# The recurrence one tile ahead of attention, values split over two iterations, eleven slab buffers at the end

## What was changed

Tiles of `xr` are made in the order 1, 2, 3, 4 and 5, 6, 7 in the iterations 1 to 6, so that iteration 7 has none. Of each quarter of the values two pairs are made at the end of iterations 2, 4 and 6 and two at the start of the next. Each iteration from 2 to 7 has one chunk, and iteration 1 has two. Five tiles of the recurrence path serve as slab buffers once its last state is made. `wr` and `wa` run one after the other, GpSimd makes 4 of their low parts where it made 6, the recurrent branch is multiplied by its merge gate before `wa` ends, and the product with `w_out` goes by halves of the contraction.

```diff
-FILL1 = {1: ("ga", 1), 3: ("q", 1), 5: ("ma", 1)}
-FILL2 = {0: ("ga", 0), 1: ("gr", 1), 2: ("v", 1), 3: ("ma", 0), 4: ("v", 2), 5: ("mr", 0), 6: ("v", 3), 7: ("mr", 1)}
+FILL1 = {1: ("ma", 0), 2: ("ga", 1), 6: ("mr", 0)}
+FILL2 = {0: ("ga", 0), 1: ("gr", 1), 3: ("q", 1), 5: ("ma", 1)}
+VALUES = {2: 1, 4: 2, 6: 3}
+XR = {1: 1, 2: 2, 3: 3, 4: 4, 5: 6, 6: 7}
...
-    jobs += [("wr", k, 1) for k in range(KT - 1)] + [("wa", k, 1) for k in range(KT - 1)]
-    jobs += [("wr", KT - 1, 1), ("wa", KT - 1, 1)]
+    jobs += [("mr", 1, 4), ("k", CT - 1, 1)]
+    jobs += [(name, k, 1) for name in ("wr", "wa") for k in range(KT)]
...
-POOL_LO = POOL_LO_START + [FIRST[job] for job in (("wr", 3), ("wr", 5), ("wa", 1), ("wa", 3), ("wa", 5), ("wr", KT - 1))]
+POOL_LO = POOL_LO_START + [FIRST[job] for job in (("wr", 3), ("wr", 6), ("wa", 1), ("wa", 4))]
...
+LATE = [FIRST["k", CT - 1]] + [FIRST["wr", kt] for kt in range(4)]
...
+        late_raw = [xpad[:, 0:D], xc[:, :], xc_hi_f[:, :], xc_lo_f[:, :], i_t[:, :]]
...
+                    if n in LATE:
+                        sy.wait_ge(s_ur, CT)
+                    elif previous is not None:
+                        sy.wait_ge(s_used, previous + 1)
... TensorE, iterations 1 to 6
+                    if i - 1 in VALUES:
+                        v = VALUES[i - 1]
+                        values(v, 2)
+                        if i == 5:
+                            gates(5, 1)
+                            values(v, 3)
+                            scores(a)
+                        else:
+                            scores(a)
+                            values(v, 3)
+                        tile_part("xr", j, ps_a, 0, KT // 2)
...
                     turn_probs(b)
+                    if i == 4:
+                        gates(4, 0)
                     tile_part("k", i, ps_b, KT // 2, KT)
                     pv(b)
...
+                    elif i == 4:
+                        gates(4, 1)
+                        pe.wait_ge(s_osum, 2 * i)
+                        tile_part("xr", 5, ps_a, 0, KT)
+                        values(q, 0)
+                        values(q, 1)
+                        gates(5, 0)
... TensorE, iteration 7 and after
-                tile_part("xr", i, ps_a, 0, KT)
+                values(3, 2)
                 scores(a)
+                values(3, 3)
...
-                branch("wa", 4, KT - 1, ps_b, ua_hi, gate_a)
-                branch("wr", KT - 1, KT, ps_a, ur_hi, gate_r)
-                branch("wa", KT - 1, KT, ps_b, ua_hi, gate_a)
+                branch("wa", 5, KT, ps_b, ua_hi, gate_a)
...
-                for b in range(2):
+                pe.wait_ge(s_yam, 1)
+                for half_kt, b in ((0, 0), (0, 1), (1, 0), (1, 1)):
... VectorE, after iteration 7
-                lo_until(LAST["wa", 4])
-                scan_input(CT - 1)
-                lo_until(LAST["wa", 5])
-                recurrence(CT - 1)
-                states_gated(CT - 1)
```

More of the change, by code:

```diff
@@ L83 @@
 N_GATE = {c: n + 1 for n, c in enumerate([c for c in CHUNKS if c[0] in ("ga", "gr")])}
-W_OUT_AFTER = [FIRST[job] for job in (("wr", 5), ("wa", 0), ("wr", 7), ("wa", 7))]
+W_OUT_AFTER = [FIRST["wa", kt] for kt in (2, 3, 4, 6)]
 SLAB_AFTER = [0, 1, 1]
@@ L90, with slots @@
 POOL_LO_START = [3, 4]
-POOL_LO = POOL_LO_START + [FIRST[job] for job in (("wr", 3), ("wr", 5), ("wa", 1), ("wa", 3), ("wa", 5), ("wr", KT - 1))]
-W_OUT_HI = [0, 2, 1, 3]
-W_OUT_EARLY = 2
+POOL_LO = POOL_LO_START + [FIRST[job] for job in (("wr", 3), ("wr", 6), ("wa", 1), ("wa", 4))]
+W_OUT_HI = [0, 1, 2, 3]
 RING_LO, RING_HI = 6, 5
+LATE = [FIRST["k", CT - 1]] + [FIRST["wr", kt] for kt in range(4)]
+def slots():
+    slot, held, freed = {}, {}, []
+    for n in range(RING):
+        if n < RING_LO:
+            slot[n] = n, None
+        elif n in LATE:
+            slot[n] = RING_LO + LATE.index(n), None
+        else:
+            first = min(held, key=held.get)
+            slot[n] = first, held.pop(first)
+        held[slot[n][0]] = n
+    return slot
+SLOT = slots()
+NTH = {n: sum(SLOT[m][0] == SLOT[n][0] for m in range(n + 1)) for n in SLOT}
 V0_TILES, V0_COLS = 3, 2 * P + HEADS
@@ L196, in build @@
         s_wohi, s_wolo = sem("w_out_hi"), sem("w_out_lo")
-        w_in_sem = [sem(f"slab_in_{n}") for n in range(RING_LO)]
+        w_in_sem = [sem(f"slab_in_{n}") for n in range(RING_LO + len(LATE))]
         s_whi, s_wlo, s_wlo_pool, s_used = sem("w_hi_ready"), sem("w_lo_ready"), sem("w_lo_pool_ready"), sem("slab_used")
@@ L380, in _, with mask_rows, gated_input @@
-                for m in POOL_LO[len(POOL_LO_START):]:
+                def mask_rows(i):
+                    pool.wait_ge(s_s, 2 * i)
+                    for h in range(2):
+                        r0 = HD * (1 - h)
+                        pool.dma_start(k_lo[r0:r0 + 3, h, :].bitcast(f32), c_d[:, 2 * i + h, :]).then_inc(s_crow, 16)
+                def gated_input(j):
+                    pool.wait_ge(s_i, j + 1)
+                    nc.gpsimd.tensor_tensor(i_t[:, :], i_t[:, :], xc[:, :], ALU.mult).then_inc(s_ix, 1)
+                    pool.wait_ge(s_ix, 2 * j + 1)
+                    nc.gpsimd.tensor_tensor(i_t[:, :], i_t[:, :], valid_b[:, :], ALU.mult).then_inc(s_ix, 1)
@@ new lines, in _ @@
+                gate_weights(0)
+                pool.wait_ge(s_fact, 3)
+                pool.wait_ge(s_fdve, 2)
+                nc.gpsimd.tensor_tensor(f_1, f_1, f_0, ALU.subtract).then_inc(s_logf, 1)
+                pool.wait_ge(s_logf, 1)
+                nc.gpsimd.tensor_tensor(f_1, f_1, valid_b[0:HEADS, :], ALU.mult).then_inc(s_logf, 1)
+                pool.wait_ge(s_chi, 1)
+                pool.dma_start(c_d[0], f_hi.bitcast(f32)).then_inc(s_c_out, 16)
+                keys_other_half(0)
@@ new lines, in _ @@
+                pool.wait_ge(s_clo, 1)
+                pool.dma_start(c_d[1], f_lo.bitcast(f32)).then_inc(s_c_out, 16)
+                gated_input(0)
+                for i in range(1, CT - 1):
+                    if i < 5:
+                        gate_weights(i)
+                    else:
+                        if i == 5:
+                            gated_input(5)
+                        gate_weights(i + 1)
+                    mask_rows(i)
+                    if i == 4:
+                        gate_weights(5)
+                    keys_other_half(i)
+                    gated_input(XR[i])
@@ L381, in _ @@
+                mask_rows(CT - 1)
+                slab_lo(POOL_LO[len(POOL_LO_START)])
+                keys_other_half(CT - 1)
+                for m in POOL_LO[len(POOL_LO_START) + 1:]:
                     slab_lo(m)
@@ L606, in _ @@
                 for i in range(1, CT - 1):
[L607 to L613, removed]
+                    a, b, j = 2 * i - 2, 2 * i - 1, XR[i]
+                    f1, f2, q = FILL1.get(i), FILL2.get(i), VALUES.get(i)
+                    if i - 1 in VALUES:
+                        v = VALUES[i - 1]
+                        values_hi(v, 2)
+                        if i == 5:
+                            gates_rest(5)
+                        else:
+                            exp_row(a)
+                        values_hi(v, 3)
+                        hi_until(LAST["v", v] + 4)
+                        if i == 5:
+                            exp_row(a)
+                        hi_until(LAST["v", v] + 5)
+                    else:
+                        hi_until(FIRST["xr", j])
+                        if i > 1:
+                            gates_rest(XR[i - 1])
+                        exp_row(a)
+                        hi_until(FIRST["xr", j] + 1)
+                    if i == 4:
+                        split_q(1)
                     probs_hi(a)
                     exp_row(b)
-                    conv_first(i)
+                    conv_first(j)
                     pv_half(a)
                     probs_hi(b)
-                    hi_until(FIRST["xr", i] + RING_HI - 1)
-                    conv_hi(i)
+                    hi_until(FIRST["xr", j] + RING_HI - 1)
+                    conv_hi(j)
                     queries_one(i)
-                    after(("xr", i))
+                    if i == 4:
+                        gate_r_sigmoid(4)
+                    after(("xr", j))
                     keys_hi(i)
@@ L625, in _ @@
                     after(("k", i))
-                    if f1:
+                    if i == 1:
+                        hi_until(LAST[f1] + 4)
+                        silu(FILL2[0])
+                        gate_r_sigmoid(1)
+                        after(f1)
+                        merge_sigmoid(f1)
+                        hi_until(LAST[f2] + 3)
+                        stage_chunk(f2)
+                    elif i == 4:
+                        gates_rest(4)
+                        conv_first(5)
+                        after(("xr", 5))
+                        values_hi(q, 0)
+                        conv_hi(5)
+                        values_hi(q, 1)
```

(173 more changed lines are left out.)

298 lines of the change are left out of this document (131 added, 167 removed).

## What the kernel has to compute

```python
h = rms_norm(x, pre_norm_w)
z = h @ w_in + b_in                                  # (1024, 1024) @ (1024, 9232)
q, k, v, f_logit, gate_a, x_r, gate_r, mg_a, mg_r = split_columns(z)
y_a = forgetting_attention(q, k, v, log_sigmoid(f_logit))        # 16 heads of 64
y_a = (y_a * silu(gate_a)) @ w_branch_a
xc = causal_depthwise_conv(x_r, conv_w, conv_b)                  # 4 taps
r, i = sigmoid(blocks(xc, rg_wa) + rg_ba), sigmoid(blocks(xc, rg_wx) + rg_bx)
y_r = rg_lru(xc, r, i, rg_lambda)                                # h_t = a_t h_{t-1} + u_t
y_r = (y_r * silu(gate_r)) @ w_branch_r
m = sigmoid(mg_a) * y_a + sigmoid(mg_r) * y_r
x = x + rms_norm(m @ w_out, post_norm_w)
```

## The kernel as it stood

| quantity | before |
|---|---|
| median of 3 runs | 521.01 us (519.0 to 523.93) |
| the profiled execution, and its span | 514.36 us, 512.4 us |
| PE / DVE / ACT / POOL busy | 463.0 / 353.8 / 304.9 / 94.6 us |
| PE busy in 0:40, 80:120, 240:280, 320:360 us | 29.37, 34.18, 37.42, 36.95 us of 40 |
| PE busy in 440:470, 470:490, 490:512.4 us | 23.63, 9.77, 15.08 us |
| DVE busy in the same three | 28.34, 17.28, 11.07 us |
| granted clock in the same three | 1.00, 0.74, 0.81 |
| DMA share in the same three | 0.86, 0.34, 0.07 |
| PE's waits in 430:512.4, line L1413, for the low part of a `wr` slab (DVE) | 5.0 us in 3 waits |
| the same line, for the merge bias of the last chunk | 1.7 us in 1 wait |
| the same line, for the low part of the last state tile | 0.9 us in 1 wait |

### One profiled run, no edit

One profiled execution on the slowest core, in us unless ns is written; L12 is line 12 of the kernel. 1 busy time (PEld: TensorE's weight loads), 2 busy tenths in 40 slices (PEclk: granted clock), 3 DMA queues, 4 the chain that ended last, 5 costly groups with the idle time before them and its releaser, 6 DMA issues. The chain is left out here.

```text
span 512.4 us, 6356 instructions; the slowest of 8 cores (503.5 to 512.4 us)
## 1 busy us (share of the span) xinstructions
PE 463.0 (90%) x2460; PEld 390.1 (76%) x2460; DVE 353.8 (69%) x432; ACT 304.9 (59%) x379; POOL 94.6 (18%) x89
## 2 busy tenths in 40 slices
PE   4899997799989999998999999979999999588565
PEld 2789885678768899886789998857899988466454
DVE  4667677859938954296599444873993567899782
ACT  4475456946894865175848532857486238876621
POOL 2004040410023004000310220004003101636000
PEclk9999999899999999999899999998999999999679
DMA  8902529631761112108412121192120213987201
GB/s 204 334 10 53 186 75 278 178 97 44 183 228 49 43 41 70 62 6 248 158 48 57 28 89 43 44 293 79 44 80 4 89 41 88 311 282 298 90 0 42
DMA packets 17468, 58.87 MB, mean 115 GB/s; under 512 B 2749, under 2 KB 2749, under 8 KB 17438
## 3 DMA queue, kind: packets, MB, share of 16 engines
q1 hardware_dynamic: 14482, 51.98, 31.9%
q0 software_dynamic: 2800, 6.40, 5.1%
q10 hardware_dynamic: 156, 0.08, 0.1%
HBM read 53.87 MB, written 0.72 MB: 107 GB/s over the span
## 5 line engine op out<-in xcount | busy, mean ns | idle before, releaser
L745 DVE TENSOR_TENSOR w_lo<-w_lo_f,w_hi 128x1024 fp32r<-128x1024 f32 (+2 forms) x73 | 93.0, 1294 | 24.7 <-ACT w_hi L394 24.4
L394 ACT ACTIVATE w_hi<-w_lo_f 128x1024 fp32r<-128x1024 f32 (+2 forms) x81 | 82.3, 1046 | 21.5 <-DMA w_lo_f<-in_slabs 20.9
L1216 PE MATMUL ps_x<-w_lo,h_hi 128*128 128x256 f32 x192 | 54.3, 283 | 0.0
L1217 PE MATMUL ps_x<-w_hi,h_lo 128*128 128x256 f32 x192 | 54.3, 283 | 0.0
L1215 PE MATMUL ps_x<-w_hi,h_hi 128*128 128x256 f32 x192 | 54.3, 283 | 0.0
L1152 PE MATMUL ps_a<-h_hi,w_hi 128*128 128x512 f32 x128 | 40.7, 400 | 3.3 <-DVE w_lo L745 3.3
L930 DVE TENSOR_REDUCE mx<-ps_s 128x1 f32<-128x1024 f32 x16 | 19.5, 1220 | 34.7 <-PE ps_s L1244 34.6
L558 ACT ACTIVATE probs<-ps_s,ngm 128x1024 f32<-128x1024 f32 x16 | 17.9, 1116 | 39.9 <-DVE ngm L932 39.8
L1152 PE MATMUL ps_b<-h_hi,w_hi 128*128 128x512 f32 x128 | 40.7, 399 | 0.0
L1152 PE MATMUL ps_a<-h_lo,w_hi 128*128 128x512 f32 x128 | 39.6, 390 | 0.0
L1152 PE MATMUL ps_b<-h_lo,w_hi 128*128 128x512 f32 x128 | 39.6, 390 | 0.0
(11 more groups left out here) (257 smaller groups left out, 1098.8 us busy)
## 6 DMA issues: line engine op xcount, KB each, us to landing
w_lo_f<-in_slabs SPq DMA_DIRECT2D x78, 512.0 KB, 6.0
k_hi<-k_hi POOLq DMA_DIRECT2D x16, 256.0 KB, 6.4
h_lo_f<-in_slabs SPq DMA_DIRECT2D x4, 1024.0 KB, 8.5
xc<-in_x SPq DMA_DIRECT2D x2, 512.0 KB, 6.2
p_t_f<-in_x SPq DMA_DIRECT2D x2, 512.0 KB, 15.1
merge<-in_b_merge POOLq DMA_DIRECT2D x2, 512.0 KB, 9.3
w_lo_f<-in_slabs SPq DMA_DIRECT2D x2, 408.0 KB, 8.7
xpad<-in_x SPq DMA_DIRECT2D x1, 512.0 KB, 5.9
```

Source lines behind the costliest of these rows:

```text
L394: nc.scalar.activation(w_hi[:, m % RING_HI, 0:width(m)], w_lo_f[:, m % RING_LO, 0:width(m)], ACT.Copy).then_inc(s_whi, 1)
L745: nc.vector.tensor_tensor(w_lo[:, m % RING_LO, 0:width(m)], w_lo_f[:, m % RING_LO, 0:width(m)], w_hi[:, m % RING_HI, 0:width(m)].bitcast(f ...
L1216: mm(dst, h_hi[:, kt, tok], wlo[:, cols], start=False, stop=False)
L1217: last = mm(dst, h_lo[:, kt, tok], whi[:, cols], start=False, stop=(kt == KT - 1))
```

## Timing with the edit

Change in run time: +2.9%.

| quantity | before | changed |
|---|---|---|
| median of 4 runs | 520.0 us (516.04 to 523.93) | 540.09 us (531.08 to 556.61) |
| ratio to before, 95% interval | | 1.0292 (1.0196 to 1.0387) |
| the profiled execution, and its span | 514.36 us, 512.4 us | 547.32 us, 545.5 us |
| first product of a branch, median of the 8 cores | 435.3 us | 462.8 us |
| from there to the end, median of the 8 cores | 71.7 us | 62.2 us |

The changed kernel is 2.9% slower. In three of its six executions on record, two of the four in the median and the profiled one among them, cores of one die ran at a lower clock (cores 2 and 3 in the profiled one), and the ratio leaves these out, so the median lies above what the ratio says. The traces are read on core 6 (span 526.3 us, before 507.9).

A forecast was written before the change was run, and what follows sets the result against it. TensorE was taken to bound the kernel up to about 440 us, VectorE after; 19.3 us of gain against 4 to 5 us of new waits, net about 15 us, gave 506 us, range 497 to 519.

The forecast's parts named there:

- 4 to 5 us of new waits: Iterations 4 and 1: allowance of 4 to 5 us for the late first gate and iteration 1's double load.
- 19.3 us of gain in the tail: Tail: sum of the forecast savings in waits, last state, clock, merged rows and start of `wr`, 19.3 us.
- Iteration 4's wait at the first gate: Iteration 4: 7 to 9 us of work before the gate, against about 10 us for VectorE's convolution and steps around it.
- its double load: Iteration 1: new waits from its double load, counted within the 4 to 5 us for iterations 1 and 4.
- The rival of the prediction: Most iterations: TensorE waits two or three us for VectorE, gap and low clock stay, 527 us; slower by over 1%: 0.11.
- the tail's gap of 6.5 us: Tail: TensorE's wait for a low `wa` slab behind tile 7's recurrence was to go, 6.5 us.
- the 0.9 us for the last state: Tail: the time for the last state was to go, 0.9 us.
- the waits of 6.7 us at the start of `wr`: Start of `wr`: five more buffers were to give back half of the 6.7 us lost, 3.4 us.
- before the first half of the merged rows is turned: Tail: the 3.6 us wait was to fall to about 1.6, since one factor is multiplied earlier.
- 6.5 were forecast for the clock: Tail: with the gap gone, matmuls, transposes and first output products run at full clock, worth about 6.5 us.

## Review

### Why the prediction was wrong

**What made the kernel slower.** TensorE came to meet work of the other engines that was not ready, in iterations 1, 4 and 5. Between 100 us and the first branch product its idle time rose from 12.9 to 30.2 us (medians of the eight cores), and on one core its busy time there rose by 10.9 us for nearly the same number of instructions, as the granted clock fell from 0.99 to 0.96. Together the branch products start 27.5 us later, and the tail, 9.5 us shorter, doesn't pay for it. The main cause is this order of the work. Three moves of single steps in the changed kernel, with the new order otherwise as it is, brought its ratio to before from 1.0292 to 1.0112 and the first branch product from 462.8 to 451.0 us. Of the three, making the slabs' low parts ahead of a sum in iteration 1 gave 1.1% alone, normalising a row ahead of a recurrence in iteration 5 gave 0.9%, and a later gate in iteration 4 gave 0.3%; the interval of each takes in part of the changed kernel's, and only the three together stand clear of it. TensorE's idle time before the branch products says the same more sharply: 27.6 us with the first, 27.0 with the second, 30.5 with the third and 24.4 with all three. The cause is thus shown for 11.8 of the 27.5 us before the branch products, or 1.8 of the 2.9%; for the rest it was read from the traces.

**The step that failed.** The prediction took 4 to 5 us of new waits in the iterations against 19.3 us of gain in the tail. What they brought was 27.5 us: 17.3 us more of idle time, and most of the rest TensorE's own work at a lower clock. Iteration 4's wait at the first gate was named, and with 5.8 to 7.3 us on the eight cores it was larger than the whole allowance; the wait for the evacuation (2.5 us) and for the sum of the second product (1.9 us) around it were not. For iteration 1 the prediction blamed its double load, but it had two chunks before as well; the cause was that VectorE's sum of the second product had moved ahead of three slabs, and that sum waits for ScalarE. For iteration 5 it had nothing, where VectorE now ran a recurrence ahead of a row that TensorE needed. The chain of the second tile through the same buffers in iteration 4 was not in the sum either. And in the iterations it priced a wait at its length, though behind the wait of 3.94 us in iteration 5 the granted clock was 0.50 and 0.52 for 3.0 and 3.2 us.

**The rival of the prediction** was a wait of two or three microseconds in most iterations and 527 us. It had the right side, and TensorE waiting for VectorE in the iterations as the cause; but the new waits were fewer and longer, 4.5, 7.3 and 3.9 us in three iterations on one core. It also let the tail's gap of 6.5 us stay, which it didn't.

**The tail.** The mechanism was right and the size was off: 19.3 us were forecast, the tail lost 9.5. Gone are the 6.5 us wait behind the recurrence, the 0.9 us for the last state, the waits of 6.7 us at the start of `wr`, all of them where half was forecast, and 1.6 us before the first half of the merged rows is turned (3.77 to 2.16 on one core, while the second half's wait rose from 0.15 to 0.61). But two new waits came in. The keys of the last two heads are now made just ahead of the branch products. Before, their copy to the other half of the partitions was issued at 428.5 us on one core, with the scores on it past 447; after, it was issued at 463.9 and the scores came at 475.8, after a wait of 5.25 us (3.4 to 5.3 on the eight cores). The copy had also become slower; it now goes beside four transfers of 1 MB for `w_out` and the last slabs, but that these slowed it was not tested. The trace's answer on `k_hi`, before and after:

```profile
L338 POOL DMA_DIRECT2D k_hi<-k_hi x1: 544/544/544, 428.5 to 428.5; - x1
...
DMA to landing us min/median/max: 6.2/6.9/7.6
```

```profile
L372 POOL DMA_DIRECT2D k_hi<-k_hi x1: 570/570/570, 463.9 to 463.9; - x1
...
DMA to landing us min/median/max: 9.9/10.6/11.3
```

The second new wait is for the first of the last two heads' rows to be normalised, 2.78 us at 485.97 us (0.3 to 3.8 on the eight cores). Three slabs' products stand between its scores and its turn, where before there were three and the next row's scores; what made the wait was not tested.

So the low clock came back into the tail too. Behind the wait at 475.8 us a pair of matmuls took 1.05 us again; the tail's granted clock rose only from 0.84 to 0.88 on one core, its busy time fell by 3.3 us where 6.5 were forecast for the clock, and its idle time by 4.0:

```profile
478.75 1.05 PE L1526 MATMUL ps_a<-w_lo,q_st 128*128 128x512 f32 x2
...
480.71 0.62 PE L1526 MATMUL ps_a<-w_lo,q_st 128*128 128x512 f32 x2
```

**What stays open.** With the three moves the kernel is still 1.1% above before. By the trace of one core 10.3 us of TensorE's waits lie in iteration 4, where two tiles share one set of buffers and so run one after the other, against 0.91 us before. That these waits are what is left was read, not tested: cutting three taps of the convolution for the two tiles in question brought the branch products 3.0 us forward, and the same cut in the kernel before brought them 2.7 us forward. A second set of buffers for tile 5 wasn't tried.

### What to carry to other kernels

When work moves between stages, list for each engine what now stands ahead of what the busiest engine waits for next, even a step of 0.3 us: if that step itself waits for a third engine, everything behind it inherits the wait. Two runs of a chain over the same buffers cost their full length in series, so a stage that takes in a second one needs filling as long as the chain (22 us here), not as long as the busy time. A gap at the end is bought at a fair price only if the stages before it had room; here they were within 13 us of full, and a new gap can cost slow matmuls behind it as well.

### What the runs showed of the hardware

**The clock after a wait.** Single waits of TensorE of 4 to 7 us were followed by some microseconds at the lower level (1.2 GHz). With a row normalised ahead of the recurrence in iteration 5 the turn of the row took 1.06 us after a wait of 0.74; in the changed kernel it took 1.94 after one of 3.94, the granted clock was 0.50 and 0.52 in the 3.0 and 3.2 us behind the wait and 1.00 after that, and pairs of matmuls took 1.05 us instead of 0.62. The Trainium skill (TensorE: Matmul & The Clock Gate, section "What's actually happening") says that the clock of the array passes a gate set by how busy the engine has lately been; this trace agrees. The price of a wait isn't a fixed one: with only the gate of iteration 4 multiplied later, the same wait was 3.94 to 3.96 us on all eight cores, and the turn behind it took from 1.06 to 1.94 us. On one of them it took 1.07, and the granted clock was 0.71 in the 2.9 us from its start and 0.71 again in the 3 us that followed.

**VectorE beside GpSimd.** In the tail of the kernel before, two steps of the recurrence on 1,024 columns took 3.44 and 3.26 us, and both overlapped a subtraction on GpSimd, from 467.44 to 469.95 us and from 470.25 to 473.25:

```profile
467.44 2.51 POOL L330 TENSOR_TENSOR w_lo<-w_lo_f,w_hi 128x1024 fp32r<-128x1024 f32 x1 [1.48 <-ACT w_hi L394]
470.25 3.00 POOL L330 TENSOR_TENSOR w_lo<-w_lo_f,w_hi 128x1024 fp32r<-128x1024 f32 x1 [0.30 <-ACT w_hi L394]
```

For the seven other tiles of the same kernel these two steps took 1.21 to 1.23 us each, and so they did in the changed kernel in all eight tiles (mean ns behind the bar and the comma):

```profile
L982 DVE SCALAR_TENSOR_TENSOR xc_lo_f<-xc_hi_f,xc_lo_f 128x1024 f32<-128x1024 f32 x8 | 9.8, 1222 | 9.3 <-ACT xc_hi_f L595 9.3
L988 DVE TENSOR_TENSOR xc_lo_f<-xc_lo_f,i_t_f 128x1024 f32<-128x1024 f32 x8 | 9.8, 1220 | 0.1
```

Each of the two long steps ends 1.1 us after GpSimd's, as if it had begun only then. So does a subtraction of a slab on VectorE that took 2.96 us from 450.05 us in place of 1.22, beside one of GpSimd from 449.53 to 451.92. A reduction with one input, which lies in PSUM, from 458.86 us, took its 1.22 us beside GpSimd's work from 458.70 to 461.18. The Trainium skill (SBUF — State Buffer, section "SBUF: two separate sides") says that a VectorE instruction with two inputs in SBUF and a GpSimd instruction that reads SBUF block each other for the whole of an instruction; the trace agrees. By these figures 4.3 of the 6.7 us that these two steps took in the tail were this blocking and not their own work; that the gap of 6.5 us would have shrunk by as much without GpSimd's work beside them is an estimate from these figures, as no run moved that work alone.
